# Attention ahead of the convolution: taps and eleven projections moved into the attention steps

**Profile.** One profiled execution on the slowest core, in us unless ns is written; L12 is line 12 of the kernel. 1 busy time (PEld: TensorE's weight loads), 2 busy tenths in 40 slices (PEclk: granted clock), 3 DMA queues, 4 the chain that ended last, 5 costly groups with the idle time before them and its releaser, 6 DMA issues.

```text
span 1630.8 us, 22664 instructions
## 1 busy us (share of the span) xinstructions
PE 1543.1 (95%) x6975; PEld 1220.7 (75%) x6976; DVE 1400.9 (86%) x1175; ACT 1030.6 (63%) x834; POOL 175.2 (11%) x133
## 2 busy tenths in 40 slices
PE   1899998589999999999999999999999999999997
PEld 1555577568888888888888888888888888888874
DVE  4398766669999999999999999999999999999987
ACT  1113744247777777777777777777777777777762
POOL 1001642000000000000100000000100000000110
PEclk9798979679999999999999999999999999999999
DMA  9933430767888883788888888789888884888855
GB/s 338 412 122 113 171 107 40 297 216 300 360 361 361 363 361 144 314 362 355 358 358 356 359 360 357 325 345 372 361 361 372 364 368 176 324 332 355 359 218 245
DMA packets 80051, 494.23 MB, mean 303 GB/s; under 512 B 13714, under 2 KB 14454, under 8 KB 26172
## 3 DMA queue, kind: packets, MB, share of 16 engines
q1 hardware_dynamic: 48908, 331.15, 49.7%
q10 hardware_dynamic: 19008, 138.42, 21.2%
q0 software_dynamic: 12112, 24.37, 4.3%
HBM read 489.15 MB, written 25.44 MB: 316 GB/s over the span
## 4 chain that ended last, share of the span: by engine, by line
PE 86%; DVE 7%; DMA 4%; issue 1%; SPq 1%; ACT 1%; DVEq 0%; ACTq 0%; POOLq 0%
PE ps L1566 31%; PE ps L1595 23%; PE ps L1569 15%; DMA w_slots<-in_w_mod 3%; DVE arena L864 2%; PE ps L1560 2%; PE ps L1549 2%; PE ps L1542 2%; PE ps L1427 2%; PE ps L1305 2%; PE ps L1532 2%; PE ps L1308 1%; PE ps L1585 1%; DVE arena L823 1%; PE ps L1341 1%
## 5 line engine op out<-in xcount | busy, mean ns | idle before, releaser
L715 ACT ACTIVATE w_ring<-w_slots 128x2048 fp32r<-128x2048 f32 x272 | 521.7, 1919 | 257.9 <-PE ps L1569 172.5
L1115 DVE TENSOR_TENSOR w_ring<-w_slots,w_ring 128x2048 fp32r<-128x2048 f32 x272 | 616.7, 2287 | 75.6 <-ACT w_ring L715 71.7
L1566 PE MATMUL ps<-w_ring,xT 128*128 128x512 f32 x2176 | 556.7, 398 | 0.0
L1566 PEld LDWEIGHTS ps<-w_ring,xT 128*128 128x128 f32 x2176 | 406.4, 189 | 86.0 <-issue 0.6
L1595 PE MATMUL ps<-w_ring,aT 128*128 128x512 f32 x1632 | 384.6, 395 | 0.0
L1595 PEld LDWEIGHTS ps<-w_ring,aT 128*128 128x128 f32 x1632 | 308.0, 189 | 67.3 <-issue 0.3
L1121 DVE TENSOR_TENSOR w_ring<-w_slots,w_ring 128x2048 fp32r<-128x2048 f32 x136 | 308.2, 2286 | 25.6 <-ACT w_ring L719 25.6
L719 ACT ACTIVATE w_ring<-w_slots 128x2048 fp32r<-128x2048 f32 x136 | 261.1, 1922 | 63.5 <-PE ps L1569 53.6
L1569 PE MATMUL ps<-w_ring,xT 128*128 128x512 f32 x1088 | 292.9, 391 | 0.0
L1569 PEld LDWEIGHTS ps<-w_ring,xT 128*128 128x128 f32 x1088 | 205.3, 189 | 44.3
L486 POOL DMA_INDIRECT ys_scratch<-arena,cur_out x33 | 63.9, 1938 | 904.5 <-ACT arena L710 904.5
(11 more groups left out here) (259 smaller groups left out, 1236.8 us busy)
## 6 DMA issues: line engine op xcount, KB each, us to landing
w_slots<-in_exp_w SPq DMA_DIRECT2D x260, 1024.0 KB, 10.0
w_slots<-in_exp_w ACTq DMA_DIRECT2D x132, 1024.0 KB, 7.4
w_slots<-in_w_mod SPq DMA_DIRECT2D x16, 1024.0 KB, 18.6
w_slots<-in_w_in SPq DMA_DIRECT2D x8, 1024.0 KB, 21.0
w_slots<-in_w_mod SPq DMA_DIRECT2D x16, 512.0 KB, 5.3
w_slots<-ys_scratch SPq DMA_DIRECT2D x4, 2048.0 KB, 11.0
w_slots<-in_w_out SPq DMA_DIRECT2D x4, 1024.0 KB, 4.8
arena<-in_x SPq DMA_DIRECT2D x1, 2048.0 KB, 14.6
```

Of the source, the lines that this page charges most:

```text
L715: nc.scalar.activation(w_ring[:, (k + off) % NRING, HI, :], w1_slots[:, k, :], ACT.Copy).then_inc(h_w1, 1)
L1115: V.tensor_tensor(w_ring[:, r, LO, :], w1_slots[:, k, :], w_ring[:, r, HI, :].bitcast(F32), ALU.subtract).then_inc(d_w1, 1)
L1566: T.matmul(ps[:, n, :], xT[:, x, k, :], w_ring[:, r, HI, 512 * n:512 * n + 512], start=False, stop=False)
```

**Timings so far.**

| what | value |
| --- | --- |
| time, median of 3 runs | 1630.12 us |
| the profiled execution, its time and its span | 1632.63 us, 1630.8 us |
| PE busy, share of the span | 1543.1 us, 95% |
| DVE busy | 1400.9 us, 86% |
| ACT busy | 1030.6 us, 63% |
| POOL busy | 175.2 us, 11% |
| 40 to 60 us: PE, DVE, ACT busy; granted clock | 14.60, 4.93, 3.46 us; 0.57 |
| 100 to 120 us | 20.00, 20.00, 1.96 us; 1.00 |
| 120 to 140 us | 16.65, 14.39, 2.55 us; 0.74 |
| 160 to 180 us | 20.00, 16.93, 12.77 us; 1.00 |
| 200 to 220 us | 17.78, 14.60, 17.57 us; 0.62 |

**Reference program.**

```python
proj = h @ w_in[l]                                   # (512, 1024) @ (1024, 2048)
y_conv = conformer_conv(proj[..., 0:512], ...)       # a * sigmoid(g); 31 causal taps per channel;
                                                     # layernorm per head of 64 channels; silu
qkv = proj[..., 512:1280]                            # 4 heads of 64
y_attn = moba_attention(q, k, v, rel_bias)           # causal, with a distance bias
y_pool = multiscale_pool(proj[..., 1280:1536], ...)  # trailing means of 2/4/8/16 less the token, a map, a scale
y_sgu = spatial_gating(proj[..., 1536:2048], ...)    # gelu; u * (tril(W) layernorm(v) + b), chunks of 128
mixed = rmsnorm per group of 256(concat(y_conv, y_attn, y_pool, y_sgu))
x = x + gate1 * (mixed @ w_out[l])
h = modulate(rmsnorm(x)); x = x + gate2 * moe_ffn(h) # 32 experts, the longest part
```

**Modification.** The order of the projection pieces becomes q and k, g and a of the first half of the channels, the first v; those seven come first (`BASE` is 7 where it was 12), and the other eleven are laid out over attention steps 0 to 12 by a table (`PROJ_AT`), with their evacuations on ACT by another (`EVAC_AT`). Twelve chunks of the conditioning product come before attention where there were eight, and four within steps 1 to 7. The 62 taps go into steps 0 to 9, six or seven in each (`TAPS_AT`), half of the channels after the other where they alternated; the convolution's transposes and its centring go into steps 10 and 11, its variance and norm into 12 and 13, its silu and squares into 14 and 15. The pooling's squares come after the last step on ACT. `sgu_var` and `sgu_norm` work in place in `pR` and no longer wait for the convolution's norm; the scratch of the squares gets a buffer of its own.

```diff
-        sq_dump = view(52, GW)
+        sq_dump = sb("sq_dump", [P, GW])[:]
...
+        PROJ = [("f", n, n) for n in range(4, 8)] + [("g", 0, 2), ("a", 0, 0), ("v", 0, None)]
+        PROJ += [("v", 1, None), ("g", 1, 3), ("a", 1, 1), ("v", 2, None), ("s", 0, None), ("s", 1, None)]
+        PROJ += [("f", 8, 10), ("f", 9, 11), ("v", 3, None), ("s", 2, None), ("s", 3, None)]
         NPROJ = len(PROJ)
-        BASE = 12
+        BASE = 7
+        BANKS = (2, 3, 4, 5, 2, 3, 4, 5, 4, 5, 4, 5, 4, 5, 4, 5, 5, 5)
+        PROJ_AT = {0: ((7, 0, 8), (8, 0, 2)), 1: ((8, 2, 8),), 2: ((9, 0, 6),), 3: ((9, 6, 8), (10, 0, 8)), 4: ((11, 0, 6),),
+                   5: ((11, 6, 8), (12, 0, 4)), 6: ((12, 4, 8), (13, 0, 2)), 7: ((13, 2, 8),), 8: ((14, 0, 6),),
+                   9: ((14, 6, 8), (15, 0, 8)), 10: ((16, 0, 6),), 11: ((16, 6, 8),), 12: ((17, 0, 8),)}
+        EVAC_AT = {0: (7,), 1: (8,), 3: (10,), 5: (11,), 6: (12,), 7: (13,), 9: (14, 15), 11: (16,), 12: (17,)}
+        TAPS_AT = (7, 6, 6, 6, 6, 7, 6, 6, 6, 6)
...
+        def evacuated(i):
+            return sum(kind != "a" for kind, _, _ in PROJ[:i + 1])
... (GpSimd, trailing means)
-            pool.wait_ge(s["e_act"], BASE)
+            pool.wait_ge(s["e_act"], evacuated(14))
             pool.wait_ge(s["v_conv"], 2 * TAPS)
... (ScalarE, in the attention loop)
-                if i == 1:
+                if i == 12:
                     root(st[:, 32:48], st[:, 16:32], HD)
-                if i == 3:
+                if i == 14:
                     act.wait_ge(s["v_cx"], 1)
                     nc.scalar.activation(rows[:, :, 0:GW], rows[:, :, 0:GW], ACT.Silu).then_inc(s["a_silu"], 1)
-                if i == 9:
+                if i == 8:
                     root(st[:, 52:54], st[:, 48:50], GW)
-                if i == 13:
+                if i == 14:
                     root(st[:, 54:56], st[:, 50:52], GW)
...
-                if 4 <= i < 8:
+                if i in (14, 15):
                     act.wait_ge(s["a_silu"], 1)
-                    square(i - 4, 0)
+                    square(2 * (i - 14), 0)
+                    square(2 * (i - 14) + 1, 0)
...
-                if 12 <= i < 16:
-                    c = i - 12
+                if 13 <= i < 17:
+                    c = i - 13
                     act.wait_ge(s["p_proj"], NPROJ)
                     act.wait_ge(l_w2[c], 112)
                     nc.scalar.activation(wo_hi[:, c, :], w2_slots[:, c, :], ACT.Copy).then_inc(s["a_woH"], 1)
-                if i in (14, 15):
-                    act.wait_ge(s["v_convE"], 1)
-                    square(2 * (i - 14), 2)
-                    square(2 * (i - 14) + 1, 2)
+            act.wait_ge(s["v_convE"], 1)
+            for t in range(NT):
+                square(t, 2)
... (VectorE)
-            for c in range(KC):
-                mod_chunk(c)
-            for c in range(2):
-                dve.wait_ge(s["p_proj"], 2 * c + 2)
...
+            for c in range(12):
+                mod_chunk(c)
+            gated_product(0)
             dve.wait_ge(s["m_modA"], 1)
...
-            dve.wait_ge(s["t_conv"], 1)
-            cps = ps[:, 6:8, :].rearrange("p b (t c) -> p (b t) c", t=2).rearrange("p t (h d) -> p (t h) d", h=NH)
-            centre(dv, cps, HD, 16, 16)
-            dve.sem_inc(s["v_cen"], 1)
+            def conv_centre(b):
+                dve.wait_ge(s["t_conv"], b + 1)
+                centre(dv[:, 8 * b:8 * b + 8, :], ps[:, 4, :].rearrange("p (g n) -> p g n", n=HD), HD, 16 + 8 * b, 8)
+                dve.sem_inc(s["v_cen"], 1)
...
             for i in range(NA + 2):
                 if i < NA:
                     att_scores(i)
-                if i < KC:
-                    mod_chunk(KC + i)
-                if i == 1:
+                if i == 4:
+                    gated_product(1)
+                if i < len(TAPS_AT):
+                    conv_taps(sum(TAPS_AT[:i]), sum(TAPS_AT[:i + 1]))
+                if i in (1, 3, 5, 7):
+                    mod_chunk(12 + i // 2)
+                if i == 7:
+                    sgu_var(0)
+                if i == 9:
+                    sgu_norm(0)
+                if i in (10, 11):
+                    conv_centre(i - 10)
+                if i == 12:
                     conv_var()
-                if i == 2:
+                if i == 13:
                     conv_norm()
-                if i == 8:
-                    sgu_var(0)
-                if i == 10:
-                    sgu_norm(0)
-                if i == 12:
                     sgu_var(1)
-                if i == 14:
+                if i == 15:
                     sgu_norm(1)
-                if i == 13:
                     dve.wait_ge(s["m_pool"], 1)
... (TensorE, before and in the loop)
-            pe.wait_ge(s["v_conv"], 2 * TAPS)
-            pe.wait_ge(s["c_bias"], 1)
-            for t in range(NT):
...
                 if i < NA:
                     att_scores(i)
-                for m in range(4 * i, min(4 * i + 4, KC * (NPROJ - BASE))):
-                    product(BASE + m // KC, m % KC)
+                if i == 10:
+                    conv_turn(0)
+                for j, lo, hi in PROJ_AT.get(i, ()):
+                    for k in range(lo, hi):
+                        product(j, k)
+                if i == 11:
+                    conv_turn(1)
+                if i == 13:
+                    spatial(0)
                 if 1 <= i <= NA:
                     att_turn(i - 1)
                 if i >= 2:
                     att_out(i - 2)
-                if i == 12:
+                if i == 14:
                     pe.wait_ge(s["g_poolT"], 1)
                     pe.wait_ge(l_pw, 64)
-                    pe.wait_ge(s["e_act"], NPROJ - 2)
+                    pe.wait_ge(s["e_act"], evacuated(NPROJ - 1))
+                    pe.wait_ge(s["v_sguE"], 4)
...
-                if i in (14, NA):
-                    b = 0 if i == 14 else 1
...
+                if i == NA:
+                    spatial(1)
```

More of the change, by code:

```diff
@@ L277, in part @@
             return slice(P * t, P * (t + 1))
[L280 to L283, removed]
+        PROJ = [("f", n, n) for n in range(4, 8)] + [("g", 0, 2), ("a", 0, 0), ("v", 0, None)]
+        PROJ += [("v", 1, None), ("g", 1, 3), ("a", 1, 1), ("v", 2, None), ("s", 0, None), ("s", 1, None)]
+        PROJ += [("f", 8, 10), ("f", 9, 11), ("v", 3, None), ("s", 2, None), ("s", 3, None)]
         NPROJ = len(PROJ)
-        BASE = 12
+        BASE = 7
[5 more added lines that the diff above has]
+        TAPS_AT = (7, 6, 6, 6, 6, 7, 6, 6, 6, 6)
         TURN = (0, 1, 6, 7)
         def proj_bank(i):
-            return ps[:, 2 + i % 4 if i < BASE else 4 + i % 2, :]
+            return ps[:, BANKS[i], :]
+        def evacuated(i):
+            return sum(kind != "a" for kind, _, _ in PROJ[:i + 1])
         ATT = [(h, q) for q in range(NT) for h in range(NH)]
@@ L614, in _ @@
                     att_evac(i - 1)
-                for j in range(NPROJ - BASE):
-                    if (KC * j + KC - 1) // 4 == i:
-                        evac(BASE + j)
-                if 4 <= i < 8:
+                for j in EVAC_AT.get(i, ()):
+                    evac(j)
+                if i in (14, 15):
                     act.wait_ge(s["a_silu"], 1)
-                    square(i - 4, 0)
+                    square(2 * (i - 14), 0)
+                    square(2 * (i - 14) + 1, 0)
                 if i in (6, 10, 14):
@@ L849, in mod_chunk, with gated_product, conv_taps @@
                     V.scalar_tensor_tensor(acc, w, cond[:, c % KC:c % KC + 1], acc, ALU.mult, ALU.add).then_inc(s["v_modB"], 1)
-            for c in range(KC):
-                mod_chunk(c)
-            for c in range(2):
-                dve.wait_ge(s["p_proj"], 2 * c + 2)
[L855 to L859, removed]
+            def gated_product(c):
+                i = (5, 9)[c]
+                dve.wait_ge(s["p_proj"], i + 1)
+                dve.wait_ge(s["e_act"], evacuated(i - 1))
+                V.tensor_tensor(ypad[:, c, PADT:PADT + S], proj_bank(i), pT[:, 2 + c, :], ALU.mult).then_inc(s["e_glu"], 1)
+                dve.wait_ge(s["e_glu"], c + 1)
+            def conv_taps(lo, hi):
+                for n in range(lo, hi):
+                    c, tap = n // TAPS, n % TAPS
                     w = taps[:, 2 * tap + c:2 * tap + c + 1]
@@ L862, in _ @@
                     if tap:
-                        dve.wait_ge(s["v_conv"], 2 * tap + c - 1)
+                        dve.wait_ge(s["v_conv"], n)
                         V.scalar_tensor_tensor(pT[:, c, :], src, w, pT[:, c, :], ALU.mult, ALU.add).then_inc(s["v_conv"], 1)
@@ L892, in conv_norm @@
             def conv_norm():
-                dve.wait_ge(s["a_sd"], 2)
+                dve.wait_ge(s["a_sd"], 3)
                 link(V.reciprocal(st[:, 16:32], st[:, 32:48]))
@@ L901, in sgu_var @@
                 t2 = slice(2 * b, 2 * b + 2)
[L902 to L907, removed]
```

(59 more changed lines are left out.)

**Forecast.** The prediction took TensorE to bound the kernel where the change acts; -5.5 us for the gap, +2 for steps 0 to 9 and +5 for the tail gave +1.5 us, so 1631.5 us, range 1623 to 1641.

**After the run.** Run time went up by 1.4%.

The kernel became slower: 1653.38 us (median of 4 runs, 1651.11 to 1655.9) against 1631.52 us, a ratio of 1.014 with a 95% interval of 1.0111 to 1.0169. That is 21.9 us. The profiled execution spans 1650.3 us, 19.5 us more than the one before, and all of the loss is made before the output projection: the first `normalise` starts at 244.16 us where it started at 222.33 us, 21.8 us later. What follows took 1406.1 us in this execution and 1408.5 us in the one before.

The account below looks back on a forecast made before the run.

Parts of the forecast that it names:

- The gap at the start: Between the column sums and attention: 3.3 us of TensorE waits plus 2.3 us of slow clock, about 5.5 us saved.
- The expert loop does not change: After attention and the output projection: the expert loop was claimed to stay as it was, adding no term.
- In steps 0 to 9 DVE has 70 us of work against TensorE's 65: Attention steps 0 to 9: DVE's larger load makes TensorE wait some 2 us at the transposes of step 10.
- One price in the sum: Attention steps 0 to 9: 62 taps were counted as 41 us of DVE's load.
- The tail costs 5 us, on ACT: Steps 12 to 16 and after: ACT's added root, silu, table loads and squares, put at 5 us.
- The strongest way to the other side: Crowded steps: engines wait in turn, about 1 us in each of 16, clock falls, near 1645 us; slower had chance 0.16.
- -5.5 + 2 + 5 us: Whole change: gap saved, TensorE's wait at step 10, and the tail's price, summed to +1.5 us.

**Why the prediction was wrong.**

The main cause of the slowdown is that the convolution's work was taken from a place where TensorE had projections to do without it, and put into attention steps where TensorE needs an answer from DVE in every step. In the changed kernel TensorE waits 26.5 us between the first scores and the first `normalise`, 24.8 of them for DVE. Less the 2.2 us that it waited in that stretch before, and the 3.3 us of gap that are saved at its start, that is 21.0 of the 21.8 us by which `normalise` is late; the median time of the kernel rose by 21.9 us. The part of DVE's load was shown by taking some of it away: with two thirds of the taps cut to 16 of 512 columns the kernel took 1644.1 us in place of 1653.4, and with GpSimd's hold on DVE and TensorE's order in the tail removed as well, 1637.4.

Point by point:

- **The gap at the start is worth 5.5 us, 3.3 of waits and 2.3 of slow clock: right for the waits, not for the clock.** The scores of step 0 follow the column sums at once, at 104.86 us. But the clock is down there too, behind column sums that feed one column each: the first sixteen matmuls take 5.24 us where those before the sums took 3.62, so 1.6 us are lost where it was 2.3, and about 4 us were saved.
- **The expert loop does not change: right.** `normalise` starts 21.8 us later, and what follows it took 1406.1 us in the profiled execution against 1408.5 before.
- **In steps 0 to 9 DVE has 70 us of work against TensorE's 65, which costs 2 us: the loads were about right, the wait drawn from them was not.** Between 105.4 and 180.2 us DVE was busy for 67.7 us and TensorE for 67.0, and neither filled the 74.8 us. TensorE waited 4.0 us for the second gated product and 3.8 us for the last taps, and twelve matmuls behind each took 7.1 and 6.5 us where others took 5.4, another 2.8 us: 10.6 in all. The forecast's own two sums are 5 us apart, and it gave no reason for only 2. The sums over ten steps hide the single step: DVE waited 1.4 and 2.8 us for TensorE in two of them, and the steps with a chunk beside the taps took DVE 7 to 11 us. One price in the sum was also wrong, that of a tap. The forecast took 0.66 us from the kernel before, where the two halves of the channels alternate. The changed kernel does one half after the other, so each tap reads what the last one wrote, and a tap takes 0.78 us, which is 7 us more for 60 of them. With that order alone put into the kernel before, 60 taps took 47.2 us instead of 39.8, TensorE waited 7.33 us for the last of them instead of 0.41, and the time rose from 1631.0 to 1636.9 us. With two thirds of the taps cut, the stretch from the first scores to those of step 14 became 6.6 us shorter and the first wait was still 1.6 us.
- **The tail costs 5 us, on ACT: this is the step that failed.** Its waits are 9.76 + 0.86 + 7.18 = 17.8 us, 16.9 of them for DVE, where the kernel before had 2.2 us, so the tail cost 15.6 us. From the start of the scores of step 14 to the first `normalise` it is 37.5 us where it was 22.0. The forecast counted ACT's added silu, roots and squares, and never DVE's work: the norm of the convolution (3.9 us) and the second variance of the gating (6.6 us with a hold of 3.6) stand between the scores of steps 13 and 14, where TensorE has no projection left. ACT was not the limit behind the first and longest of these waits; it too stood idle for 8.5 us, for DVE. When the norm and the variance were moved behind the scores of step 14 (with the pooling's matmuls already behind those of step 15), the wait of 8.7 us for DVE became one of 7.6 us for ACT a step later, and the time stayed (1650.7 against 1649.3 us). TensorE then waited for an evacuation of 0.6 us that ACT does after the silu, and the silu waited for the moved norm; whether the silu's place or the amount of late work holds the time is not settled by this.
- **GpSimd was left out of the sum.** Its four subtractions for the low part of `w_out`, 4.5 us each, now meet DVE's late norms. One DVE operation on 2 elements took 3.8 us and two that take 0.7 us alone took 4.9, 12.0 us more than usual together. In the kernel before, one DVE operation was held too, for 5.0 us, and TensorE did not wait there. With a memset in place of the subtractions the three took 1.05, 0.69 and 0.69 us, and the kernel took 1645.6 us, 7.8 us less. The Trainium skill, on the page "SBUF — State Buffer", section "Who interferes with whom", says that a DVE instruction with two inputs in SBUF contends with a GpSimd instruction that reads SBUF and not with one that only writes it, that the one which comes second is blocked for the whole of the other, and that `tensor_scalar` can take the shared pair as well. The traces agree: the two-input operations were held by the subtraction (4.9 us) and not by the memset (0.69 us), the `TENSOR_SCALAR` by both (3.77 and 1.05 us).
- **The strongest way to the other side was 1645 us, by about 1 us lost in each of 16 crowded steps: the side was right and the way was not.** Most steps lose nothing on TensorE; four waits make 24.8 of the 26.5 us.
- **TensorE's order had a small share.** The pooling's matmuls wait for the first half of the gating, and the scores of step 15 stood behind them, so DVE then waited 5.9 us for TensorE in turn. With the pooling matmuls after those scores the kernel took 1649.3 us, 4.1 us less; the wait itself went only from 9.8 to 8.7 us, and the first `normalise`, now 7.1 us earlier, met the last subtraction and took 3.4 us where it had taken 1.2.

Set beside the forecast's -5.5 + 2 + 5 us, the measured terms are about -4 + 10.6 + 15.6 = 22.2 us.

What stays open is the rest. With two thirds of the taps cut, the memset in place of the subtractions and the pooling's matmuls moved, all at once, the kernel took 1637.4 us and was still 6.4 us slower than the one before, although the first two of these edits leave work out that the kernel before does. TensorE's waits of 6.0, 3.3 and 3.5 us at the end of it are for DVE and ACT; they were not taken apart further. What the kernel before would gain without its subtractions was not measured.

**What to carry to other kernels.**

Work that one engine does beside another's independent work is free only there. Before it is laid into steps in which the two exchange results, add up every engine's load for each step and not for all of them, and look first at the last steps, where nothing is left to fill a wait: here a gap of 3.3 us was closed at the price of 24.3 us of further waits. A duration read from the trace holds for the order of instructions that it was read in, and the engine with little to do (GpSimd at a tenth of the span) can still stretch the path if its long operations come to lie beside short ones of DVE: 12.0 us of longer DVE operations here, where the kernel before had 4.4.

**What the runs showed of the hardware.**

- A tap on DVE that waits for the one straight before it, and reads what that one wrote, starts 0.79 us after it; where it waits for and reads the one before that, 0.66 us (128x512 float32, 30 and 60 in a row). The wait and the data changed together, so which of them costs the 0.12 us is open. The Trainium skill, "VectorE: DVE Perf Modes", section "The DRAIN you can't avoid", says that a semaphore after each of 8 copies costs nothing extra. No run here takes the semaphores away: both orders of the taps have one after each.
- A `TENSOR_SCALAR` of 128x2 elements took 3.77 us while GpSimd subtracted 128x2048 elements for 4.49 us, and both ended within 0.05 us of each other. Beside a memset of 1.80 us it took 1.05 us, and both again ended together. The same operation took 0.17 us with no GpSimd operation beside it (165.81 us).
- After a wait of 9.76 us sixteen small matmuls took 3.75 us. The stretch from 220 to 240 us was granted 0.50 of the full speed, the lower level of 1.2 GHz, with PE idle for 8 of its 20 us, and the sixteen matmuls of the gating took 3.65 us in it against 2.00 us at 203.7 us, where the clock was up.
